# x by token blocks, its second half behind the first gate/up slab, eight leading pairs, the down matrix in one block

### Which function is being tuned?

```python
for l in range(2):
    mod = (silu(cond) @ w_ada[l] + b_ada[l]).reshape(-1, 9, 1024)
    hh = rms_norm(x, g[0]) * (1 + mod[:, 1]) + mod[:, 0]
    x = x + 0.5 * mod[:, 2] * ((silu(hh @ w_gate) * (hh @ w_up)) @ w_down)   # 1024 -> 2816 -> 1024
    hh = rms_norm(x, g[1]) * (1 + mod[:, 4]) + mod[:, 3]
    x = x + mod[:, 5] * mixer_l(hh)
    hh = rms_norm(x, g[2]) * (1 + mod[:, 7]) + mod[:, 6]
    x = x + 0.5 * mod[:, 8] * swiglu_2(hh)
```

### Which lines change?

x is stored as two blocks of 512 tokens, in memory and on chip, so that a half is one run of 16 KB on each partition. The first half is loaded at once; the second is issued when the first gate/up slab has landed, and GpSimd issues slab 2 only when that half has landed. The first SwiGLU block has eight leading tiles instead of four; the squares and sums of block 1 move behind pairs 3 and 4, its normalisation between pairs 5 to 7. The gate slabs of the modulation, (0, 4) and (0, 5), move from pairs 8 and 16 to pairs 14 and 20. All 11 pieces of the first down matrix and `BD` (512 KB) are issued directly after slab 3, instead of two after each of the slabs 3 to 8. The other three SwiGLU blocks keep their order. In every other place `X[:, c, tk(t)]` becomes `X[:, t, c, :]`, and y is stored in the new order.

```diff
-PAIRS = [(f, 0) for f in range(4)] + [(f, 1) for f in range(4)]
-PAIRS += [(f, t) for f in range(4, 20) for t in range(2)]
-PAIRS += [(20, 0), (21, 0), (20, 1), (21, 1)]
-POS = {ft: i for i, ft in enumerate(PAIRS)}
-NP = len(PAIRS)
+
+LEAD = (8, 4, 4, 4)
+PAIRS = []
+for _n in LEAD:
+    PAIRS.append([(f, 0) for f in range(_n)] + [(f, 1) for f in range(_n)]
+                 + [(f, t) for f in range(_n, 20) for t in range(2)] + [(20, 0), (21, 0), (20, 1), (21, 1)])
+POS = [{ft: i for i, ft in enumerate(p)} for p in PAIRS]
+NP = len(PAIRS[0])
 
 
 ADA_PRO = [(0, 2), (0, 3), (0, 0), (0, 1)]
-ADA_GU = {0: {8: (0, 4), 16: (0, 5)},
+ADA_GU = {0: {14: (0, 4), 20: (0, 5)},
...
-    xin = din("xin", [128, 8, T])
+    xin = din("xin", [2, 128, 8, 512])
...
-    X = sb("X", [128, 8, T], F32)
+    X = sb("X", [128, 2, 8, 512], F32)
...
 # pe_program, ffn
                 q.wait_ge(s_hid, pair - 1)
                 mm8(PS[pg + 1], w[:, 8:16], cols, t, s_um)
+                if p == 4 and fi == 0:
+                    for c in range(8):
+                        ss(b1, c)
                 if p in ADA_GU[fi]:
                     q.wait_ge(s_rs, 2 * b1 + 1)
                     ada(*ADA_GU[fi][p])
...
-        for c in range(16):
-            ss(c // 8, c % 8)
+        for c in range(8):
+            ss(0, c)
...
 # act_program, ffn
+            p0 = fi * NP
+            n = 0
+            if fi == 0:
+                for p in range(4):
+                    silu(p)
+                for c in range(4):
+                    square(1, c, s_x[1], 16)
+                silu(4)
+                for c in range(4, 8):
+                    square(1, c, s_x[1], 16)
+                n = 5
             rsqrt(NORM[l, sub] + 1)
-            p0 = fi * NP
-            silu(p0)
+            silu(p0 + n)
             hmod(l, sub, 1, 0, 3)
-            silu(p0 + 1)
+            silu(p0 + n + 1)
             hmod(l, sub, 1, 3, 6)
-            silu(p0 + 2)
+            silu(p0 + n + 2)
             hmod(l, sub, 1, 6, 8)
-            for p in range(3, NP):
+            for p in range(n + 3, NP):
...
 # act_program, start
-        for t in range(2):
-            for c in range(8):
-                square(t, c, s_x[t], 16)
-            if t == 0:
-                rsqrt(0)
-                hmod(0, 0, 0, 0, 8)
+        for c in range(8):
+            square(0, c, s_x[0], 16)
+        rsqrt(0)
+        hmod(0, 0, 0, 0, 8)
...
 # dve_program, ffn
+            n = 5 if fi == 0 else 0
+            for p in range(n):
+                hidden(fi, p)
             normed(b1, 0, 3)
-            hidden(fi, 0)
+            hidden(fi, n)
             normed(b1, 3, 6)
-            hidden(fi, 1)
+            hidden(fi, n + 1)
             normed(b1, 6, 8)
-            for p in range(2, NP):
+            for p in range(n + 2, NP):
...
 # pool_program, ffn
             for use in ffn_uses(fi):
+                if use == ("f", 0, 2):
+                    q.wait_ge(s_x[1], 16)
                 load(use)
-                if use[0] == "f" and 3 <= use[2] < 9:
+                if fi == 0 and use == ("f", 0, 3):
+                    for i in range(NG):
+                        load_down(fi, i)
+                    e.dma_start(out=BD[:], in_=bd_d).then_inc(s_bd, 16)
+                if fi > 0 and use[0] == "f" and 3 <= use[2] < 9:
                     for i in range(2 * (use[2] - 3), min(NG, 2 * (use[2] - 3) + 2)):
                         load_down(fi, i)
-                    if fi == 0 and use[2] == 4:
-                        e.dma_start(out=BD[:], in_=bd_d).then_inc(s_bd, 16)
...
 # sp_program
-        for t in range(2):
-            e.dma_start(out=X[:, :, tk(t)], in_=xin[:, :, tk(t)]).then_inc(s_x[t], 16)
+        e.dma_start(out=X[:, 0], in_=xin[0]).then_inc(s_x[0], 16)
         e.dma_start(out=SB2[:], in_=sb2_d).then_inc(s_sb2, 16)
+        q.wait_ge(s_ring[SLOT["f", 0, 0]], FULL["f", 0, 0])
+        e.dma_start(out=X[:, 1], in_=xin[1]).then_inc(s_x[1], 16)
```

More of the change, by code:

```diff
@@ L90, in ffn_uses @@
     out = []
-    for p, (f, t) in enumerate(PAIRS):
+    for p, (f, t) in enumerate(PAIRS[fi]):
         if f % 2 == 0 and t == 0:
@@ L162, in build @@
     stab_d = din("stab", [128, 8, 1024], BF16)
-    yout = dout("yout", [128, 8, T])
+    yout = dout("yout", [2, 128, 8, 512])
     nk_o = dout("nk", [128, 4, T])
@@ L315, in given_up @@
         if use[0] == "f":
-            return s_um, use[1] * NP + max(POS[f, t] for f in (2 * use[2], 2 * use[2] + 1) for t in range(2)) + 1
+            return s_um, use[1] * NP + max(POS[use[1]][f, t] for f in (2 * use[2], 2 * use[2] + 1) for t in range(2)) + 1
         if use[0] == "a":
@@ L386, in ffn @@
                     for f in range(NF):
-                        q.wait_ge(s_hid, fi * NP + POS[f, t] + 1)
+                        q.wait_ge(s_hid, fi * NP + POS[fi][f, t] + 1)
                         ins = e.matmul(PS[4 + g % 2], WD[:, f, d * 128:(d + 1) * 128], HID[:, f, tk(t)],
@@ L677, in square @@
             q.wait_ge(s_ss, 8 * (b - 1) + c + 1)
-            act(SQ[:, c, :], X[:, c, tk(b % 2)], AF.Square).then_inc(s_sq, 1)
+            act(SQ[:, c, :], X[:, b % 2, c, :], AF.Square).then_inc(s_sq, 1)
         def rsqrt(b):
@@ L925, in normed @@
                 q.wait_ge(s_h, 8 * b + c - 2)
-                tt_(TMP[(8 * b + c) % 3], X[:, c, tk(b % 2)], RS[b % 2], ALU.mult).then_inc(s_tm, 1)
+                tt_(TMP[(8 * b + c) % 3], X[:, b % 2, c, :], RS[b % 2], ALU.mult).then_inc(s_tm, 1)
         def hidden(fi, p):
             pair = fi * NP + p
-            f, t = PAIRS[p]
+            f, t = PAIRS[fi][p]
             q.wait_ge(s_sg, pair + 1)
@@ L956, in ffn @@
                     q.wait_ge(s_dn, fi * 16 + t * 8 + d + 1)
-                    stt(X[:, d, tk(t)], PS[4 + d % 2], gate_of(l, sub, d), X[:, d, tk(t)], ALU.mult, ALU.add).then_inc(s_xup, 1)
+                    stt(X[:, t, d, :], PS[4 + d % 2], gate_of(l, sub, d), X[:, t, d, :], ALU.mult, ALU.add).then_inc(s_xup, 1)
                     if t == 0 and d in ADA_DN[fi]:
@@ L968, in out_proj @@
                     q.wait_ge(s_om, l * 16 + t * 8 + d + 1)
-                    stt(X[:, d, tk(t)], PS[4 + d % 2], gate_of(l, 1, d), X[:, d, tk(t)], ALU.mult, ALU.add).then_inc(s_ox, 1)
+                    stt(X[:, t, d, :], PS[4 + d % 2], gate_of(l, 1, d), X[:, t, d, :], ALU.mult, ALU.add).then_inc(s_ox, 1)
                     if t == 1 and d >= 2:
@@ L1323, in sp_program @@
                 q.wait_ge(s_xup, 48 + t * 8 + d + 1)
-                e.dma_start(out=yout[:, d, tk(t)], in_=X[:, d, tk(t)]).then_inc(s_yo, 16)
+                e.dma_start(out=yout[t, :, d, :], in_=X[:, t, d, :]).then_inc(s_yo, 16)
         q.wait_ge(s_nst, 16)
@@ L1483, in make_in_maps @@
             m["cv"] = np.zeros((2, 128, 8, 64), np.float32)
-        m["xin"] = ca(x.T.reshape(8, 128, T).transpose(1, 0, 2))
+        m["xin"] = ca(x.reshape(2, 512, 8, 128).transpose(0, 3, 2, 1))
         m["par"] = p
@@ L1502 @@
         r = res[c]
-        y = np.asarray(r["yout"]).transpose(2, 1, 0).reshape(T, D)
+        y = np.asarray(r["yout"]).transpose(0, 3, 2, 1).reshape(T, D)
         if c in SAMPLE_CORES:
```

### What did one profiled run look like?

How to read it: one execution, slowest core, us unless ns; L and a number is a source line. 1 busy time by engine, 2 the same in 40 slices (tenths; PEclk the granted TensorE clock), 3 DMA queues, 4 the chain that set the end, 5 groups by cost and what they waited for, 6 DMA issues and landing times.

```text
span 1443.3 us, 18023 instructions; the slowest of 8 cores (1427.8 to 1443.3 us)
## 1 busy us (share of the span) xinstructions
PE 1269.0 (88%) x6900; PEld 590.0 (41%) x7024; DVE 407.3 (28%) x613; ACT 416.3 (29%) x597; POOL 99.9 (7%) x162
## 2 busy tenths in 40 slices
PE   0179999999767758998899999999998999999999
PEld 0034444444334323443344444444443444444444
DVE  0031121126657345521121232111124025121111
ACT  0161111133766764611111341111134016111100
POOL 1001000003001000011000001100000000110000
PEclk9999999999989878998999999999999999999999
DMA  9909985605433353379974107997416103896011
GB/s 147 179 29 156 168 143 93 113 0 108 93 70 68 65 95 67 59 124 165 167 142 89 31 1 115 172 175 127 75 25 169 36 1 59 137 167 120 6 53 59
DMA packets 29731, 139.53 MB, mean 97 GB/s; under 512 B 5072, under 2 KB 5328, under 8 KB 18000
## 3 DMA queue, kind: packets, MB, share of 16 engines
q0 software_dynamic: 22096, 121.12, 49.7%
q1 hardware_dynamic: 7552, 17.25, 3.8%
HBM read 251.07 MB, written 8.40 MB: 180 GB/s over the span
## 4 chain that ended last, share of the span: by engine, by line
PE 78%; DMA 7%; ACT 4%; another core or an unknown queue 4%; issue 3%; DVE 3%; POOL 0%; ACTq 0%; DVEq 0%; POOLq 0%; SPq 0%
PE pp L335 42%; PE pp L388 21%; DMA RING<-wada 6%; PE pp L408 3%; ACT SCR L673 2%; PE pp L617 2%; PE pp L616 2%; PE pp L345 2%; PE pp L356 2%; PE pp L510 1%; PE pp L495 1%; PE pp L441 1%; PE pp L498 1%; DMA nk<-SCR 1%
## 5 line engine op out<-in xcount | busy, mean ns | idle before, releaser
L335 PE MATMUL pp<-H,RING 128*128 128x512 bf16 x3004 | 682.0, 386 | 26.0 <-DVE SCR L1004 10.6
L335 PEld LDWEIGHTS pp<-H,RING 128*128 128x128 bf16 x3072 | 302.8, 99 | 391.4 <-issue 47.0
L673 ACT ACTIVATE SCR<-pp 128x512 f32<-128x512 f32 (+3 forms) x254 | 161.9, 638 | 535.0 <-PE pp L335 501.5
L388 PE MATMUL pp<-HID,WD 128*128 128x512 bf16 x1380 | 309.9, 379 | 1.8
L873 DVE TENSOR_TENSOR HID<-SCR,pp 128x512 bf16<-128x512 f32 x176 | 121.0, 687 | 473.6 <-PE pp L335 472.7
L388 PEld LDWEIGHTS pp<-HID,WD 128*128 128x128 bf16 x1408 | 137.6, 98 | 165.1
L876 DVE SCALAR_TENSOR_TENSOR X<-pp,COEF,X 128x512 f32<-128x512 f32 x96 | 72.1, 751 | 290.6 <-PE pp L388 250.6
L673 ACT ACTIVATE SCR<-X 128x512 bf16<-128x512 f32 x96 | 58.7, 625 | 286.4 <-DVE X L876 227.8
L345 PE MATMUL pp<-SC,RING 128*128 128x1 bf16 x1152 | 34.5, 164 | 54.9 <-DMA RING<-wada 53.5
L873 DVE TENSOR_TENSOR SCR<-X,SCR 128x512 f32<-128x512 f32 x96 | 62.5, 685 | 61.6 <-ACT SCR L673 61.5
L673 ACT ACTIVATE H<-SCR,MOD,COEF 128x512 bf16<-128x512 f32 x96 | 72.1, 805 | 7.5 <-DVE SCR L873 6.4
(11 more groups left out here) (80 smaller groups left out, 534.1 us busy)
## 6 DMA issues: line engine op xcount, KB each, us to landing
RING<-wgu POOLq DMA_DIRECT2D x44, 1024.0 KB, 17.7
RING<-wada POOLq DMA_DIRECT2D x36, 1024.0 KB, 11.4
WD<-wdn POOLq DMA_DIRECT2D x44, 512.0 KB, 23.1
RING<-win POOLq DMA_DIRECT2D x5, 1024.0 KB, 9.8
X<-xin SPq DMA_DIRECT2D x2, 2048.0 KB, 69.9
RING<-wout POOLq DMA_DIRECT2D x4, 1024.0 KB, 9.6
yout<-X SPq DMA_DIRECT2D x16, 256.0 KB, 2.0
RING<-btab POOLq DMA_DIRECT2D x4, 896.0 KB, 8.5
```

The source lines that it names most:

```text
L335: ins = e.matmul(out, wv[:, k, cols], H[:, k, tk(t)], start=k == 0, stop=k == 7)
L388: ins = e.matmul(PS[4 + g % 2], WD[:, f, d * 128:(d + 1) * 128], HID[:, f, tk(t)], start=f == 0, stop=f == NF - 1)
L673: return e.activation(out=out, in_=in_, func=func, **kw)
```

### How fast was the old version?

| | |
|---|---|
| time, median of 3 runs | 1441.46 us (1440.33 the lowest) |
| profiled execution | 1444.85 us, span of its slowest core 1443.3 us |
| spans of the 8 cores | 1427.8 to 1443.3 us |
| PE busy | 1269.0 us (88%) |
| DVE, ACT, POOL busy | 407.3, 416.3, 99.9 us |
| `RING<-wgu`, `RING<-wada` | 44 and 36 loads of 1024 KB, 17.7 and 11.4 us to landing (median) |
| `WD<-wdn` | 44 loads of 512 KB, 23.1 us |
| H of block 0, ACT, x8 | 5.75 us busy |
| `X<-xin` | 2 loads of 2048 KB, 69.9 us |
| software queue (GpSimd's), whole span | 121.12 MB, 49.7% of 16 engines' span |

### What happened to the run time?

Faster: a run takes 1.1% less time than it did.

The changed kernel took 1426.0 us against 1441.2 (medians of 6 runs each). The ratio is 0.989, 95% interval 0.9872 to 0.9908: about 15 us faster. Two of the six runs before and one of the six after took over 1600 us, in a second, slower state that comes with either kernel; all ratios in this document leave such runs out. The profiled execution has a slowest core of 1430.1 us. Pairs are counted from 0 in the text, as in the code: pair 8 is the ninth.

What follows compares the result with a forecast made beforehand. The prediction took the kernel, where the change acts, to be bound by its transfers, then by TensorE. A 38 us earlier start, mostly given back in waits, left 20 us: 1441.5 - 20 = 1421 us, range 1411 to 1432.

Steps and rivals of the forecast that it cites:

- The frame: First gate/up product: TensorE starts 38 us earlier, most of it given back in waits for transfers, leaving a 20 us gain.
- 5.2 us per MB: Loading of x: price as time at full use of the queues, 10.3 us for a half.
- x's first half and four slabs take 39 us: Kernel start: 10.3 us for the half, 24.7 for four modulation slabs, about 4 for the start.
- H is ready and TensorE starts at about 47: Before the first gate/up product: H's 8 operations take 5.75 us, slab 0 landed at 45; start 38 us earlier.
- TensorE waits 18.64 us for the second gate slab before: Kernel before: the slab queues behind down matrices, TensorE waits 18.64 us and resumes at 148.56 us.
- TensorE waits 9 us for slab 2 at pair 4: First SwiGLU block: pairs of slabs 0 and 1 done at 61 us, slab 2 lands at 70, a 9 us wait.
- pair 8 starts at 86.7 us, forecast 86: First SwiGLU block: pair 8 was to begin at about 86 us.
- The gate slab behind the down matrix lands at 119 and is waited for 9 us, slab 4 for 2: Down matrix and BD hold the queue until 113 us; pair 14 ends at 110; slab 4 lands at 125.
- Pair 17, forecast for 128.5 us: First SwiGLU block: pair 17 starts at about 128.5 us against 148.56, nothing changing behind it, so 20 us gained.
- The forecast's bound: Gate slab behind the down matrix: without that wait the gain would be about 30 us.
- The rival way to a slower time: Down matrix block delays gate slab, slabs 4 and 5 two slab times; clock falls in waits: 1450 us, no separate chance.

### Why the prediction held, and which of its terms did not

The forecast was 1421 us, range 1411 to 1432, by an earlier first product most of which is given back in waits for transfers. Measured: 1426.0 us against 1441.2, a gain of 15 us where 20 were forecast. The frame held, an early start most of which is lost again, but two of the waits that it was summed from had other causes or did not come, so that part of the agreement is luck.

**The main cause is the length of x's runs in memory.** With the new layout of x alone and nothing else changed, the kernel took 1419.2 us, ratio 0.9855, a gain of 20 us; the whole change has 0.989, so its other parts took back about 5. The forecast never priced the layout by itself: it charged x 5.2 us per MB, as in the kernel before, where in the changed kernel it is 0.214*70/4.39 = 3.4. In runs of 2 KB a half of x has 1024 packets, which share the DMA engines with the slabs of the other queue. The queues from 4 to 15 us, kernel before, core 2 (packets, MB, share of 16 engines; q0 carries the slabs, q1 x):

```profile
q0 software_dynamic: 166, 1.23, 74.1%
q1 hardware_dynamic: 165, 0.34, 17.4%
```

166 packets of the slabs stand beside 165 of x, but 1.23 MB beside 0.34. The same stretch of the changed kernel, core 7, with 16 KB runs:

```profile
q1 hardware_dynamic: 121, 1.82, 57.7%
q0 software_dynamic: 73, 0.60, 38.2%
```

x's first half lands at 16.2 us instead of 65.8, and the modulation slabs are no later (the last is used at 39.8 us against 40.8). The Trainium skill, "DMA: Bandwidth & Descriptors", section "Queues, rings and completion order", says that an engine takes turns between the queues packet by packet. The equal counts of before agree; the 121 to 73 of after do not fit equal turns, and no run here shows why. Both repeat: with everything changed but the order of x in memory the counts in that stretch were 174 and 171, with the layout alone 79 and 127. In the first of these runs the first half landed at 55.8 us and the kernel took 1431.4 us.

**"x's first half and four slabs take 39 us": right** (39.54 is the landing of the fourth slab).

**"H is ready and TensorE starts at about 47": wrong by 7 us.** The first product starts at 53.8. Eight activations for H were counted, but in TensorE's order the eight sums of squares stand behind the fourth modulation slab although the squares were done at 20.6. So 3.6 us of sums, a table load of 1.28 and two activations come first. With the sums put ahead of the last three modulation slabs the start moves to 46.5 us (mean of the cores), as the forecast had it.

**In the changed kernel an earlier start is not what sets the time.** With that earlier start the kernel took 1423.4 us, ratio 0.9887 against 0.9888: no gain that can be told. Of the 6.5 us 0.3 are left when eight pairs are done; TensorE waits at pair 4 for slab 2 instead (4.00 us on the profiled core).

**"TensorE waits 18.64 us for the second gate slab before": a misreading.** That number is the time from the transfer's issue to its landing in the chain of waits; TensorE stood 2.16 us. The sum used only the end of the wait, 148.56 us, so it was not harmed, but the picture of a long wait to be won back was false.

**"TensorE waits 9 us for slab 2 at pair 4": did not happen** on the profiled core, and was 0.97 us on the one core that had it. The pairs began 7 us later than forecast, and slab 2 landed in that time. The two errors cancelled, which is luck: pair 8 starts at 86.7 us, forecast 86.

**"The gate slab behind the down matrix lands at 119 and is waited for 9 us, slab 4 for 2": near.** It landed at 121.7 and was waited for 10.8 us, with no wait for slab 4. Pair 17, forecast for 128.5 us, starts at about 131.6 (an estimate: 122.71, two pairs at 3.5, and 1.9 lost to the clock, see below). So 17 us are won there against 148.56, and not 20; that is 3 of the 5 us that are missing, made up, roughly, of the slab's 2.7 us and the clock's 1.9, less the wait for slab 4 that did not come.

What was missed is that the block of the down matrix is not the reason. The forecast's bound said that without the wait behind it the gain would be about 30 us. With the down matrix spread again this wait vanished, the next gate slab was waited for 8.7 us instead, and the ratio was 0.9882 against 0.9888: no gain that can be told.

**What is given back comes with the eight leading tiles and the later places of the gate slabs.** Put beside the layout alone, the two together cost 9 us: 1428.3 against 1419.2. The leading tiles hold all four ring slots until pair 9, four pairs longer than before. The DMA engines stood still for about 25 us there, against 17 with the layout alone, and the second gate slab, (0, 5), asked for at 121 us behind the slabs and down pieces, was waited for 8.8 us, against 2.0.

The deferred second half and the later sums of block 1 win 6 us of the 9 back: with them, and the down matrix spread as before, the kernel took 1422.4 us (ratios 0.9921 and 0.9882). Its products start 10.8 us earlier, so that (0, 5) is asked for at 115 us instead of 121. The block of the down matrix fills the gap of the DMA engines, but adds nothing that can be told: with it the kernel took 1425.7 us, ratio 0.9888.

**Where the mean over the cores puts the difference to the layout alone.** The changed kernel starts its products 10.3 us earlier (53.0 against 63.3), loses 3.9 us over the first eight pairs, 13.4 over the next nine, and wins 1.1 by the 44th, which it finishes 5.9 us later. Two parts of that loss are in the granted clock. Windows of the changed kernel, core 7 (PE and PEld busy, DVE, ACT, POOL, granted clock, DMA share, GB/s):

```profile
53.80:60.00 6.20, 6.20 (x19) 2.36 (x20) 0.24 (x1) 1.88 (x2) 1.19 (x3) 0.63 0.42 156
...
122.00:128.00 6.00, 6.00 (x48) 2.76 (x46) 0.16 (x1) 0.60 (x1) 0.00 (x0) 0.61 1.04 176
```

In both stretches the granted clock is for the most part at the lower of its two levels, 1.2 GHz (0.5) instead of 2.4. By the record it fell while TensorE stood 9.57 us for H and 10.8 us for the slab. At the full level 112 products took 24.33 us, 217 ns each, so that 80 need 17.4 us and 96 need 20.9; the 80 behind the first wait took 19.68 and the 96 behind the second 22.80. That is 2.3 and 1.9 us lost. Only the second is plainly the price of the stand. Ahead of the first the record gives 1.00, but the products do not bear it out: the eight sums at 40.64 took 446 ns each, those at 73.30 took 236. TensorE was slow there already, and a first product without the stand might have been slow too. The Trainium skill, "TensorE: Matmul & The Clock Gate", section "What's actually happening", says that the array's default is half rate and that activity releases it. Both stretches agree, with a clock that is back at 1.00 in the rows from 60 and from 128 us. With the layout alone the sums of block 1 ran right ahead of the first product and took the slow stretch (0.50 from 54 to 63 us): the clock was 0.98 from the first product on.

```profile
54.00:63.00 9.00, 3.85 (x8) 0.83 (x8) 3.13 (x5) 8.64 (x15) 0.00 (x0) 0.50 1.01 167
63.00:68.00 5.00, 5.00 (x24) 2.33 (x24) 2.68 (x5) 4.16 (x6) 0.00 (x0) 0.98 0.85 156
```

The rival way to a slower time, the block pushing the gate slab back by two more slab times, did not come: it landed 3 us behind the sum. The clock did fall in the wait, as that rival had it, but this cost 1.9 us.

Left open: how the 9 us divide between the pair order and the later places of the gate slabs, which were changed together, and how the 6 us won back divide between the deferral and the later sums.

### What carries over to other kernels?

When two queues load at once, look at the packets of each, not only at its bytes: a transfer in short runs can get a small share and be late although it is issued first. Here a layout in which each partition's half of x is one run was worth more than the whole new order of the work. Price each part of a change by itself: parts that gain beside a slow transfer can cost once it is fast, as 8 us won and 5 us lost here. Read a wait from the engine's idle time in the timeline; a transfer in the chain of waits is as long as its way from issue to landing. Before more work is put ahead of a ring's first release, ask what the queue does until then: slots that are held are transfers not asked for.

### What did the runs show of the hardware that was not expected?

- The two queues moved equal numbers of packets while both had short ones to move, 166 and 165 in 11 us, whatever their sizes (7.4 KB and 2.1 KB each on average). With 16 KB runs the counts were 73 and 121, and the two together moved 2.42 MB instead of 1.57 in those 11 us.
- A stand of 10.8 us of TensorE cost 1.9 us more behind it, by the slower clock. A much shorter one can cost some too. In the kernel before, the four cores that waited 2.08 to 2.80 us for the gate slab (0, 5) have a clock of 0.52 to 0.80 from 148 to 154 us, and the four that waited 0.21 to 1.61 us have 1.00. With the layout alone waits of up to 2.08 us left it at 1.00. The rows of core 2 before (2.16 us) and of core 4 with the layout alone (1.99 us):

```profile
148.00:154.00 6.00, 5.76 (x32) 2.56 (x31) 1.02 (x3) 0.60 (x1) 0.00 (x0) 0.75 1.03 173
```

```profile
125.00:131.00 6.00, 5.92 (x56) 3.08 (x54) 1.02 (x3) 0.60 (x1) 0.00 (x0) 1.00 0.99 165
```

- The recorded clock can be wrong early in a run. It reads 1.00 for core 7 of the changed kernel from 40.6 to 46 us, where eight products took 3.57 us; eight of the same shape took 1.89 at 73.30.
